# Rounding w_out's first two rows during the last branch chunk, its low parts on VectorE alone, and router scale columns by strided loads

### What is the reference?

```python
ada = (cond @ w_ada[l] + b_ada[l])[:, None, :]
sh1, sc1, gt1, sh2, sc2, gt2 = jnp.split(ada, 6, axis=-1)
...
mix = (gate_hg * y_hg + gate_pool * y_pool) @ w_out[l]
h = h + gt1 * rms_norm(mix, g_post_mix[l])

hn = rms_norm(h, g_pre_ffn[l]) * (1.0 + sc2) + sh2
y = hierarchical_moe(hn, w_router_group[l], b_router_group[l], ...)
h = h + gt2 * rms_norm(y, g_post_ffn[l])
```

### Which lines change?

ScalarE rounds rows 0 and 1 after the first half (b = 0) of the last branch pair, into the weight slots that this half has set free (offsets 82 and 90); rows 2 and 3 follow the last branch matmul, and rows 4 to 7 the end of the branch. VectorE makes all eight low parts, those of rows 0 and 1 between the two halves. The projection of tile 0 waits for the first two banks only. `gain_columns` and the copy behind it are gone; `cols2` is filled by two strided loads much earlier. Router weights and biases are loaded ahead of the gain rows and of `x`.

```diff
-        woh = at("woh", [P, KC, D], F32R, o + 98)
+        woh = [at("woh0", [P, D], F32R, o + 82), at("woh1", [P, D], F32R, o + 90)]
+        woh += [at(f"woh{k}", [P, D], F32R, o + 98 + 4 * k) for k in range(2, KC)]
...
-        cols2 = at("cols2", [P, 2, KC], F32, o + 91.75)
+        cols2 = small[:, 176:192].rearrange("p (a k) -> p a k", a=2)
...
-        POOL_ROWS = [2, 5, 7]
-        DVE_ROWS = [k for k in range(KC) if k not in POOL_ROWS]
+        EARLY = 2
... # sync engine: after the load of poolw, in the w_in stage
+                    for a, piece in ((0, 4), (1, 2)):
+                        sp.dma_start(cols2[:, a], ada_d[piece:piece + 2, :].rearrange("a (j p) -> p (a j)", p=P), allow_slow_non_contiguous=True).then_inc(Z["s_rowl"], 16)
... # sync engine: after the last branch matmul
+            sp.dma_start(wr[:, :, 0:G], w_rg[0].rearrange("(k p) n -> p k n", p=P)).then_inc(Z["s_wr"], 16)
+            sp.dma_start(wr[:, :, G:G + E], w_re[0].rearrange("(k p) n -> p k n", p=P)).then_inc(Z["s_wr"], 16)
+            (the two brow loads)
             for r, piece in ((0, 0), (1, 4), (2, 2), (3, 6)):
                 sp.dma_start(rows[:, r], ...)
             sp.wait_ge(Z["s_free"], N_A + 2 * KC)
             for t in range(2):
                 sp.dma_start(xr[:, t], xv[t]).then_inc(Z[f"s_xr{t}"], 16)
-            (the same four loads of wr and brow)
... # ScalarE
+            def w_out_high(k):
+                act.wait_ge(s_wraw[max(k // 2 - 1, 0)], 64 if k < 4 else 32)
+                do(woh[k][:], wraw(k), ACT.Copy).then_inc(Z["s_woh"], 1)
... # ScalarE, in branch(m, more), behind the copy into hnh
+                        if not more and b == 1 and hf == 0:
+                            act.wait_ge(Z["s_mm"], N_CH)
+                            for k in range(EARLY, 4):
+                                w_out_high(k)
+                    if not more and b == 0:
+                        act.wait_ge(Z["s_mm"], N_CH - 1)
+                        for k in range(EARLY):
+                            w_out_high(k)
...
-            act.wait_ge(Z["s_mm"], N_CH)
-            for k in range(KC):
-                (round row k)
+            for k in range(4, KC):
+                w_out_high(k)
... # TensorE
-            pe.wait_ge(Z["s_free"], N_A + 2 * KC)
             def project(t, hooks):
+                if t < 2:
+                    pe.wait_ge(Z["s_free"], N_A + 2 * KC - 1 + t)
...
-                    hooks = {3: gain_columns, 5: shift_row}
+                    hooks = {5: shift_row}
... # VectorE
+            def w_out_low(k):
+                dve.wait_ge(Z["s_woh"], k + 1)
+                V.tensor_tensor(wol[:, k], wraw(k), woh[k][:].bitcast(F32), ALU.subtract).then_inc(Z["s_wolv"], 1)
+
+            def mixed(m, last):
                 (the gating of one pair)
+                    if last and b == 0:
+                        for k in range(EARLY):
+                            w_out_low(k)
+            with dve.Fori(0, KC // 2 - 1) as pair:
+                own.enter(pair, 4)
+                mixed(pair * 2, False)
+            own.leave(KC // 2 - 1)
+            mixed(KC - 2, True)
+            for k in range(EARLY, KC):
+                w_out_low(k)
+            dve.wait_ge(Z["s_rowl"], 96)
... # GpSimd
-            for k in POOL_ROWS:
-                pool.wait_ge(Z["s_woh"], k + 1)
-                PL.tensor_tensor(wol[:, k], wraw(k), woh[:, k].bitcast(F32), ALU.subtract).then_inc(Z["s_wolp"], 1)
```

More of the change, by code:

```diff
@@ L165, in build @@
         hn2 = at("hn2", [P, 2, D], F32, o + 194)
[L166 to L169, removed]
+        h2T = at("h2T", [P, KC, P], F32, o + 102)
+        wr = at("wr", [P, KC, G + E], F32, o + 94)
+        brow = at("brow", [P, G + E], F32, o + 95.5)
+        junk = at("junk", [P, D], F32, o + 98)
         mm_t = at("mm_t", [P, D], F32, o + 202)
@@ L248, in build @@
             s_sil s_a s_aT s_aTh s_aTl s_ycp s_yst s_res s_yn s_ysum s_ysq s_ysd s_fin s_gst0 s_gst1 s_ebl
-            s_ovd s_dve s_act s_pool_own s_settled s_sg s_bg s_accp s_scaled s_hnv s_woh s_wolv s_wolp s_msd s_ha s_hsd s_mgq s_dve_ov """.split()
+            s_ovd s_dve s_act s_pool_own s_settled s_sg s_bg s_accp s_scaled s_hnv s_woh s_wolv s_msd s_ha s_hsd s_mgq s_dve_ov """.split()
         Z = {n: sem(n) for n in names}
@@ L393, in _ @@
             sp.wait_ge(Z["s_mm"], N_CH)
+            sp.dma_start(wr[:, :, 0:G], w_rg[0].rearrange("(k p) n -> p k n", p=P)).then_inc(Z["s_wr"], 16)
+            sp.dma_start(wr[:, :, G:G + E], w_re[0].rearrange("(k p) n -> p k n", p=P)).then_inc(Z["s_wr"], 16)
+            sp.dma_start(brow[:, 0:G], b_rg[0].partition_broadcast(P)).then_inc(Z["s_wr"], 16)
+            sp.dma_start(brow[:, G:G + E], b_re[0].partition_broadcast(P)).then_inc(Z["s_wr"], 16)
+            sp.wait_ge(Z["s_rowl"], 32)
             for r, piece in ((0, 0), (1, 4), (2, 2), (3, 6)):
@@ L398, in _ @@
                 sp.dma_start(xr[:, t], xv[t]).then_inc(Z[f"s_xr{t}"], 16)
[L399 to L402, removed]
             def hn2_out(t):
@@ L696, in _ @@
             branch(KC - 2, False)
-            act.wait_ge(Z["s_mm"], N_CH)
-            for k in range(KC):
-                act.wait_ge(s_wraw[max(k // 2 - 1, 0)], 64 if k < 4 else 32)
-                do(woh[:, k], wraw(k), ACT.Copy).then_inc(Z["s_woh"], 1)
+            for k in range(4, KC):
+                w_out_high(k)
             def turned(t):
@@ L1039, in project @@
                     if t == 0:
[L1041 to L1044, removed]
+                        pe.wait_ge(Z["s_wolv"], k + 1)
                         pe.wait_ge(Z["s_hn"], HN0 + 2 * (k + 1))
-                    for n, (l, r) in enumerate(((hnh, woh), (hnh, wol), (hnl, woh))):
+                    for n, (l, r) in enumerate(((hnh, woh[k][:]), (hnh, wol[:, k]), (hnl, woh[k][:]))):
                         for q in range(2):
-                            last = mm(A[2 * (t % 2) + q][:, :], l[:, k, tk], r[:, k, q * HALF:(q + 1) * HALF],
+                            last = mm(A[2 * (t % 2) + q][:, :], l[:, k, tk], r[:, q * HALF:(q + 1) * HALF],
                                       k == 0 and n == 0, k == KC - 1 and n == 2)
@@ L1064, in route @@
                 if t == 0:
-                    pe.wait_ge(Z["s_modc"], 3)
+                    pe.wait_ge(Z["s_modc"], 2)
                 else:
@@ L1072, in route @@
                 last.then_inc(Z["s_rt"], 1)
[L1074 to L1078, removed]
             def shift_row():
                 pe.wait_ge(Z["s_wr"], 64)
-                pe.wait_ge(Z["s_modc"], 2)
+                pe.wait_ge(Z["s_rowl"], 32)
                 for k in range(KC):
@@ L1523, in _ @@
                 V.tensor_tensor(ml[:, g], mixr[:, g], mh[:, g].bitcast(F32), ALU.subtract).then_inc(Z["s_ml"], 1)
-            with dve.Fori(0, KC // 2) as pair:
-                m = pair * 2
-                own.enter(pair, 4)
+            def w_out_low(k):
+                dve.wait_ge(Z["s_woh"], k + 1)
+                V.tensor_tensor(wol[:, k], wraw(k), woh[k][:].bitcast(F32), ALU.subtract).then_inc(Z["s_wolv"], 1)
+            def mixed(m, last):
                 for b in range(2):
@@ L1553, in _ @@
             dve.wait_ge(Z["s_vecT"], 3)
-            V.tensor_copy(cols2[:].rearrange("p a k -> p (a k)"), A[6][:, 0:2 * KC]).then_inc(Z["s_modc"], 1)
-            dve.wait_ge(Z["s_modc"], 2)
-            dve.wait_ge(Z["s_vecT"], 4)
             own.link(V.tensor_tensor(brow[:], A[7][:, 0:G + E], brow[:], ALU.add))
```

### What does the profiler show before the change?

How to read it: one execution, slowest core, us unless ns; L and a number is a source line. 1 busy time by engine, 2 the same in 40 slices (tenths; PEclk the granted TensorE clock), 3 DMA queues, 4 the chain that set the end, 5 groups by cost and what they waited for, 6 DMA issues and landing times.

```text
span 1466.7 us, 19285 instructions
## 1 busy us (share of the span) xinstructions
PE 1312.1 (89%) x6383; PEld 1093.2 (75%) x6383; DVE 1009.9 (69%) x1277; ACT 769.6 (52%) x921; POOL 274.7 (19%) x175
## 2 busy tenths in 40 slices
PE   1689999989999999898999399999999999999950
PEld 1567788778888888786887278888888888888840
DVE  6977663015666655445456688888888888888858
ACT  5311132333444443534232468888778887878832
POOL 2712221111111111345000111111111111111022
PEclk9999999999999999899999599999999999999985
DMA  9446321220232213464222789999999999999966
GB/s 372 144 144 216 101 63 45 101 94 15 79 99 72 73 64 122 172 213 149 86 108 106 297 324 425 421 415 414 415 410 415 413 415 412 414 412 417 382 241 241
DMA packets 121089, 349.14 MB, mean 238 GB/s; under 512 B 10374, under 2 KB 60614, under 8 KB 96476
## 3 DMA queue, kind: packets, MB, share of 16 engines
q1 hardware_dynamic: 104736, 289.37, 51.5%
q10 hardware_dynamic: 9404, 34.13, 5.8%
q0 software_dynamic: 6912, 25.17, 4.5%
HBM read 306.67 MB, written 41.96 MB: 238 GB/s over the span
## 4 chain that ended last, share of the span: by engine, by line
PE 85%; DVE 7%; DMA 3%; issue 2%; ACT 2%; POOL 0%; SPq 0%; ACTq 0%; DVEq 0%; POOLq 0%
PE bank L841 81%; PE bank L1143 2%; DVE acc L1288 2%; PE bank L1168 1%; DMA adab<-in_w_ada_dram 1%; ACT gt L492 1%; DMA xg<-hn_d,idxt 1%; DVE xt L1309 1%; DVE yo L1831 1%; DVE el L1739 1%; DVE yo L1814 1%; DMA hn_d<-hn 0%; DVE val L1338 0%; PE bank L1060 0%; DMA Y<-y_d,dest 0%
## 5 line engine op out<-in xcount | busy, mean ns | idle before, releaser
L1739 DVE TENSOR_TENSOR el<-raw,eh 128x2048 fp32r<-128x2048 f32 x192 | 430.6, 2284 | 35.4 <-ACT eh L492 35.3
L492 ACT ACTIVATE eh<-raw 128x2048 fp32r<-128x2048 f32 x192 | 356.6, 1911 | 8.0 <-PE bank L841 3.3
L841 PE MATMUL bank<-hnh,wh 128*128 128x512 f32 x576 | 230.5, 400 | 0.5
L841 PE MATMUL bank<-hnh,wl 128*128 128x512 f32 x576 | 228.6, 397 | 0.0
L841 PE MATMUL bank<-hnl,wh 128*128 128x512 f32 x576 | 227.8, 395 | 0.0
L841 PE MATMUL bank<-eh,xTh 128*128 128x512 f32 x512 | 206.5, 403 | 1.4 <-DVE xTl L1743 1.4
L841 PE MATMUL bank<-el,xTh 128*128 128x512 f32 x512 | 200.2, 391 | 0.0
L1861 POOL TENSOR_TENSOR wl<-raw,wh 128x1024 fp32r<-128x1024 f32 x44 | 110.4, 2509 | 431.0 <-ACT wh L492 431.0
L841 PE MATMUL bank<-eh,xTl 128*128 128x512 f32 x512 | 158.8, 391 | 0.0
L841 PEld LDWEIGHTS bank<-hnh,wh 128*128 128x128 f32 x576 | 109.0, 189 | 29.8 <-issue 8.0
L1919 POOL COPY idxc<-idxt 128x1 int32 x30 | 50.9, 1695 | 413.4 <-PE bank L1143 413.4
(11 more groups left out here) (278 smaller groups left out, 2096.4 us busy)
## 6 DMA issues: line engine op xcount, KB each, us to landing
raw<-in_w_exp_gate_dram SPq DMA_DIRECT2D x64, 1024.0 KB, 7.5
raw<-in_w_exp_up_dram SPq DMA_DIRECT2D x64, 1024.0 KB, 8.3
raw<-in_w_exp_down_dram SPq DMA_DIRECT2D x64, 1024.0 KB, 6.9
adab<-in_w_ada_dram SPq DMA_DIRECT2D x24, 1024.0 KB, 9.8
y_d<-yy ACTq DMA_DIRECT2D x32, 512.0 KB, 8.1
raw<-in_w_in_dram SPq DMA_DIRECT2D x40, 256.0 KB, 3.1
spill<-gt ACTq DMA_DIRECT2D x20, 512.0 KB, 3.0
raw<-in_w_gate_dram SPq DMA_DIRECT2D x32, 256.0 KB, 5.1
```

The costliest lines, as they stand in the source:

```text
L492: return nc.scalar.activation(out_, in_, f, **kw)
L841: return nc.tensor.matmul(dst, l, r, start=start, stop=stop, **kw)
L1739: V.tensor_tensor(el[:, slot], raw6[:, slot], eh[:, HOME[slot]].bitcast(F32), ALU.subtract).then_inc(Z["s_plo"], 1)
```

### How fast was the old version?

| | us |
|---|---|
| median of 3 runs | 1468.43 (1466.83 to 1469.18) |
| the profiled execution's own time | 1468.49 |
| its span | 1466.7 |
| TensorE busy (matmuls) | 1312.1 (89%) |
| VectorE busy | 1009.9 (69%) |
| ScalarE busy | 769.6 (52%) |
| GpSimd busy | 274.7 (19%) |
| mean granted TensorE clock | 0.959 of full |

### What was expected?

TensorE was taken to pace the hand-over from branch stage to first projection tile; 4.6 us idle, 3.7 us gain columns, 2.5 and 1.7 us clock sum to 12.5 us saved, all on the path. Forecast 1456.2 us, range 1453.5 to 1461.5.

### Did it help?

Faster: a run takes 0.7% less time than it did.

| | before | after |
|---|---|---|
| median, us | 1468.43 (1466.83 to 1470.56, 5 runs) | 1459.09 (1456.84 to 1460.34, 5 runs) |
| ratio, 95% interval | | 0.993 (0.9918 to 0.9942) |
| span of the profiled execution | 1466.7 | 1457.2 |
| mean granted TensorE clock | 0.959 | 0.963 |

The change saves 9.34 us by the medians; the interval of the ratio makes it 8.5 to 12.0 us. The time lies inside the forecast range, 2.9 us above the forecast time.

What follows compares the result with a forecast made beforehand.

Steps and rivals of the forecast that it cites:

- the columns: TensorE, first tile of the output projection: the gain-column matmuls vanish, 3.7 us; slow stretch 698.9 to 702.0 gives back 1.7 us.
- the early rounding: Branch stage to projection: w_out rows 0 and 1 rounded during the last branch chunk cut TensorE's 5.46 us idle, saving 4.6 us.
- the sum by parts: Hand-over to projection tile 0: 4.6 us idle, 3.7 us gain columns, 2.5 and 1.7 us clock, sum 12.5 us.
- the clock: TensorE in 687.0 to 692.3 and 698.9 to 702.0: back at full clock, matmuls give back about 2.5 and 1.7 us.
- should land in time: Reordered loads: router weights go ahead of the gain rows and x, which were expected to land in time.
- 0.9 us before row 2: TensorE wants w_out row 2 at about 684.4 us, VectorE has it at about 685.3 us: 0.9 us idle stays.
- 1.24 us a row on VectorE: Low parts of w_out after row 2: VectorE's 1.24 us per row beats TensorE's 1.36 us.
- The forecast of no cost: Strided loads near 217 us, 2,048 four-byte packets: through before the next w_in load is wanted some 11 us later.
- about 9 us for the two: Load queue near 217 us: both strided loads through in about 9 us, from 4.27 us for 1,024 small router packets.
- The strongest case for slower: First two projection tiles: TensorE's clock stays at 0.5, 96 matmuls add 19 us, about 1475 us; slower 0.03.

### Why was the prediction right, and where its steps were off?

**What held.** The forecast was 1456.2 us (1453.5 to 1461.5) and the time 1459.09, down from 1468.43. It said that TensorE is what counts where the branch stage hands over to the first tile of the output projection, and that this stretch gets about 12.5 us shorter. Counted from the start of the last branch matmul to VectorE's first use of tile 0, it went from 26.86 to 15.25 us by the traces, 11.6 us less; it is called the hand-over below. Three things that TensorE used to wait for, or was slowed by, were taken away together: the rounding of w_out's first row behind the branch stage (5.46 us idle), the 16 one-column matmuls for the router's gain columns (3.73 us), and the two stretches near half clock, one behind the idle time and one behind the columns.

**The main cause is a hand-over that is 11.6 us shorter because three waits were removed at once, and the worths of the three do not add.** The low parts of w_out, the gain rows from memory and the router weights from memory all became ready between 687 and 698 us in the kernel before. Taking one away lets TensorE run into the next. With the early rounding and VectorE's low parts alone the kernel took 1469.17 us, against 1469.48 us for the kernel before on that chip: nothing, since TensorE waited 2.51 us for the gain rows and made the columns at half clock in 6.42 us. With the strided columns and the new order of loads alone it gained 5.39 us. With the whole change but the old order of loads it gained 0.79 us, since TensorE waited 5.29 us for the router weights. With the whole change but the gain columns made on TensorE the gain rows landed last, TensorE waited 4.88 us for them, and the kernel was 3.33 us slower than before. Only all of it together gives 9.34 us. The new order of loads with nothing else changed was not timed.

**The step that was wrong: the sum by parts.** The prediction booked 4.6 us for the early rounding, 3.7 us for the columns and 4.2 us for the clock as if each stood by itself, and mentioned the loads only as something that should land in time. The total came out near because the three were indeed removed together. As prices of the single parts the numbers are wrong: the early rounding with VectorE's low parts is worth 0.3 us alone and 9.34 - 5.39 = 4.0 us on top of the rest, and the order of loads, booked at nothing, is worth 9.34 - 0.79 = 8.6 us on top of the rest. The columns, booked at 3.7 us and 1.7 us of slow clock, cost 9.34 + 3.33 = 12.7 us when they are put back under the new order of loads, and 0.5 us under the old one (1469.17 against 1468.69 us). These differences are of gains that are each uncertain by 1 to 2 us. A reader who had shipped only the largest booked item would have gained nothing.

**The idle time that stays.** Forecast was 0.9 us before row 2, and that was 0.84 us. Not forecast was a second wait of 0.56 us before row 3: VectorE's low part for it took up to 2.3 us instead of 1.21, while GpSimd was still at its last low part of the branch. So the gap gave back 5.46 - 1.40 = 4.1 us and not 4.6. The remaining 11.6 - 4.1 = 7.5 us stand against 3.7 + 2.5 + 1.7 = 7.9 us forecast for the columns and the clock.

**VectorE alone.** The forecast took 1.24 us a row on VectorE as faster than TensorE's 1.36 us. It was: after row 3 TensorE never waited for a low part. With the low parts of rows 2, 5 and 7 given back to GpSimd, which started row 2 only at 685.87 us and took 3.3 us, TensorE waited 5.26 us for row 2 and the gain fell to 4.75 us. With rows 0 and 1 not early, but all low parts on VectorE, the gain was 6.92 us (4.6 to 8.5), and the hand-over 3.4 us longer than with the whole change.

**The strided loads.** The forecast of no cost held, but not its size of about 9 us for the two, which was taken from the 4.27 us that the router load held the queue. That was the backlog ahead of the router load: the same load held the queue for 0.58 us once it went first. The strided loads took 1.54 us of the queue at 218.4 us and 3.6 us to land, and the next w_in load was issued at 228.97 us, 0.61 us later than before, when the loads ahead of them already ran 0.63 us late. Among the kernels of this study the last branch matmul started at 680.0 to 682.4 us, at 682.17 us in one without strided loads and at 680.61 us in one with them.

**The slow clock.** The strongest case for slower was that the clock stays near 0.5 through two tiles. It was 1.00 in every window from 682 to 708 us, where TensorE's longest idle time was 0.84 us.

**From 11.6 to 9.3 us.** What lies outside the hand-over (span less hand-over) was 1439.8 us in the trace before, 1441.9 in the one after, and 1440.1 to 1442.6 in the six further kernels, each with one or two parts of the change undone, in no order that follows what they undo. Of the 2.1 us between before and after, 0.95 lie ahead of the hand-over and 1.16 behind it. The whole span of the kernel before alone varied from 1466.4 to 1470.4 us in 21 runs on one chip. So chance is the likely reason for the short rest in the trace before, though one trace each cannot show it, and the interval of the measured gain, 8.5 to 12.0 us, covers 11.6. What makes that rest vary by 2.8 us stays open; part of it is there before TensorE's first long run of matmuls (79.76 us before, 80.42 after).

### What carries over to other kernels?

When an engine waits for several inputs that become ready close together, find when each one is ready before pricing any of them: the worth of removing one is bounded by the next, and a change that shows nothing alone may be a needed part of one that gains. Put small loads that are wanted soon ahead of large ones on the same queue, and check what then lands last. Work shared between VectorE and GpSimd on SBUF operands can be slower than VectorE alone; here sharing it took the gain from 9.34 to 4.75 us, in part because GpSimd was free late.

### What did the runs show of the hardware that was not expected?

- Tiny matmuls were nearly twice as dear behind idle time. The gain columns took 3.73 us at a granted clock of 1.00, but 6.42 us behind 2.51 us of idle time and 6.98 us behind 4.88 us; the shift row took 1.87 us at full clock and 3.63 us behind 5.29 us of idle time. In these three kernels, and in the kernel before behind its columns, the full-size matmuls that followed ran near half clock for some 4 to 5 us more.
- The time that a load held the sync queue followed what was queued ahead of it and not its size: the router's expert weights (128 KB) held it for 4.27 us behind 3 MB of other loads and for 0.58 us with only a 16 KB load ahead, and a bias load of 2 KB held it for 3.69 and 0.58 us in the same two kernels; two strided loads of 1,024 elements of four bytes each held it for 1.54 us together.
